# One opening block, input splits inside the streams that read them, and a single sigmoid stream

**Profiler page.** How to read it: one execution, slowest core, us unless ns; L and a number is a source line. 1 busy time by engine, 2 the same in 40 slices (tenths; PEclk the granted TensorE clock), 3 DMA queues, 4 the chain that set the end, 5 groups by cost and what they waited for, 6 DMA issues and landing times. The chain is left out here.

```text
span 4188.5 us, 60600 instructions
## 1 busy us (share of the span) xinstructions
PE 3723.1 (89%) x25774; PEld 3305.2 (79%) x25774; DVE 2038.7 (49%) x1984; ACT 1763.3 (42%) x1711; POOL 1663.8 (40%) x663
## 2 busy tenths in 40 slices
PE   7788888799999998787888799999998889979988
PEld 6787787688888887676878688888887788878777
DVE  4545532555555555544533555554555433244454
ACT  4415333544443444415343544444445324544433
POOL 0425555399990000324556299993000124540000
PEclk9999999899999999998989899999999979999999
DMA  5413334477774554413334477775554623335543
GB/s 169 140 52 107 113 116 142 153 231 238 235 238 171 181 190 131 141 52 96 106 118 131 138 238 234 240 235 176 191 181 159 201 63 106 121 103 186 165 151 121
DMA packets 380589, 655.51 MB, mean 157 GB/s; under 512 B 14912, under 2 KB 191952, under 8 KB 379504
## 3 DMA queue, kind: packets, MB, share of 16 engines
q1 hardware_dynamic: 365488, 598.24, 43.7%
q0 software_dynamic: 14912, 54.53, 3.8%
HBM read 645.37 MB, written 6.29 MB: 156 GB/s over the span
## 5 line engine op out<-in xcount | busy, mean ns | idle before, releaser
L213 PE MATMUL ps<-x_parts,w_hi 128*128 128x512 f32 x6160 | 2195.5, 401 | 120.7 <-ACTq L419 43.1
L184 ACT ACTIVATE w_hi<-weight_ring 128x2048 fp32r<-128x2048 f32 (+1 forms) x564 | 1065.8, 1890 | 1627.2 <-PE ps L214 1085.9
L214 PE MATMUL ps<-x_parts,w_lo 128*128 128x256 f32 x6160 | 1734.7, 282 | 0.0
L213 PEld LDWEIGHTS ps<-x_parts,w_hi 128*128 128x128 f32 x6160 | 1171.2, 190 | 418.9 <-issue 53.0
L192 DVE TENSOR_TENSOR w_lo<-weight_ring,w_hi 128x2048 fp32r<-128x2048 f32 x392 | 959.7, 2448 | 1073.7 <-ACT w_hi L184 1073.7
L192 POOL TENSOR_TENSOR w_lo<-weight_ring,w_hi 128x2048 fp32r<-128x2048 f32 (+1 forms) x172 | 792.5, 4611 | 1432.0 <-ACT w_hi L184 1431.9
L214 PEld LDWEIGHTS ps<-x_parts,w_lo 128*128 128x128 f32 x6160 | 1177.0, 191 | 0.0
L538 PE MATMUL ps<-x_parts,w_hi 128*128 128x256 f32 x2592 | 791.0, 305 | 138.7 <-POOL w_lo L192 76.2
L539 PE MATMUL ps<-x_parts,w_hi 128*128 128x256 f32 x2592 | 754.6, 291 | 0.0
L540 PE MATMUL ps<-x_parts,w_lo 128*128 128x256 f32 x2592 | 753.3, 291 | 0.0
L538 PEld LDWEIGHTS ps<-x_parts,w_hi 128*128 128x128 f32 x2592 | 519.5, 200 | 173.5 <-POOL w_lo L192 94.8
(11 more groups left out here) (389 smaller groups left out, 2639.5 us busy)
## 6 DMA issues: line engine op xcount, KB each, us to landing
weight_ring<-in_w_in SPq DMA_DIRECT2D x212, 1024.0 KB, 5.2
weight_ring<-in_w_ffn_gate SPq DMA_DIRECT2D x88, 1024.0 KB, 5.3
weight_ring<-in_w_ffn_up SPq DMA_DIRECT2D x88, 1024.0 KB, 5.3
weight_ring<-in_w_ffn_down SPq DMA_DIRECT2D x88, 1024.0 KB, 5.2
spare<-in_w_ada POOLq DMA_DIRECT2D x96, 512.0 KB, 4.4
weight_ring<-in_w_out SPq DMA_DIRECT2D x32, 768.0 KB, 4.8
weight_ring<-in_w_out SPq DMA_DIRECT2D x24, 1024.0 KB, 5.1
weight_ring<-in_w_br_a SPq DMA_DIRECT2D x8, 1024.0 KB, 5.1
```

The costliest lines, as they stand in the source:

```text
L184: core.nc.scalar.activation(core.w_hi[:, g % 2, at], core.ring[:, (self.start + g) % RING, at], ACT.Copy)\
L213: mm(out, hi, core.x_parts[:, x, :, :].rearrange("p a t -> p (a t)"), start=first, stop=False)
L214: return mm(out[:, 0:T], lo, core.x_hi[:, x, :], start=False, stop=last)
```

**Timings so far.**

| what | value |
|---|---|
| time, median of three runs | 4196.0 us |
| time of the profiled execution | 4190.33 us |
| span of the profile | 4188.5 us |
| TensorE busy | 3723.1 us (89%) |
| VectorE busy | 2038.7 us (49%) |
| ScalarE busy | 1763.3 us (42%) |
| GpSimd busy | 1663.8 us (40%) |
| DMA traffic: mean; first 40th of the span; highest 40th | 157; 169; 240 GB/s |
| SyncE begins to issue the last opening transfer | 10.63 us, for 2.43 us |
| lower-bound stage, first to last instruction | 13.52 to 17.04 us |

**Computes.**

```python
def first_block(x, ...):
    lb_cum = jnp.cumsum(jax.nn.softmax(hgrn_lb_logits.astype(jnp.float32), axis=0), axis=0)
    lower_bounds = lb_cum - lb_cum[0]
    h = x
    for l in range(DEPTH):
        u = rms_norm(h, norm_pre_mix[l])
        p = (u @ w_in[l]).astype(jnp.float32)
        ...
        mixed = jnp.concatenate([o_ret, o_hgrn, o_ml, o_rw], axis=-1).astype(h.dtype) @ w_out[l]
        h = h + rms_norm(mixed, norm_post_mix[l])
        ...

def hybrid_layer(x, ...):
    ...
    ya = (oa * jax.nn.silu(za.astype(F32))).astype(x.dtype) @ w_br_a
    yb = (ob * jax.nn.silu(zb.astype(F32))).astype(x.dtype) @ w_br_b
    merged = jax.nn.sigmoid(ma) * ya + jax.nn.sigmoid(mb) * yb
    out = merged @ w_out
    return x + (gate[:, None, :] * rms_norm_2(out, g_post)).astype(x.dtype)
```

**Patch.** The first stage of loads is dissolved: the first stream's Block issues them itself (`inputs`), in another order (a piece of the constants, the input, the vectors, two slabs, the other constants, two slabs). In that first Block VectorE instead of ScalarE multiplies by the norm's weight, and the high part of slab 0 is made before the root. The lower-bound stage becomes an object `Bounds`, whose steps are issued beside the last slabs of the same stream. `Split` makes an input's high and low parts inside the stream that reads it, quarter by quarter, in three places (`out_ret` of each layer, `br_a`, `out`). The two sigmoid projections, which are adjacent in columns and in destination, become one stream.

```diff
@@ -277,6 +277,8 @@
                 self.split_next(eng, part, after)
+            if self.beside is not None and i is None:
+                self.beside(eng, part, self.n_slabs - 1 - g)
             if g % self.slabs == self.slabs - 1:
@@ -359,11 +361,11 @@
-    def run(self, after=None, ahead=RING, pool=None, moves=None, lead=None, post=None):
+    def run(self, after=None, ahead=RING, pool=None, moves=None, lead=None, post=None, inputs=None, beside=None):
...
         slabs, trips = self.slabs, self.trips
-        self.post = post
+        self.post, self.beside = post, beside
         self.begin(after)
@@ -371,6 +373,8 @@
             def _(sp):
+                if inputs is not None:
+                    inputs(sp)
                 self.prefetch(sp)
@@ -765,29 +769,66 @@
-def split_stage(core, sources, add=None, x0=0):
+def split_stage(core, src, x0):
     nc = core.nc
-    high, summed = core.sig("x_high"), core.sig("normed")
-    src = [x[:, n:n + 4, :] for x in sources for n in range(0, x.shape[1], 4)]
+    high = core.sig("x_high")
+    quarters = range(0, src.shape[1], 4)
     with nc.Block() as block:
...
         def _(act):
-            for q, x in enumerate(src):
-                if add is not None:
-                    act.wait_ge(*summed.at(q + 1))
-                nc.scalar.activation(core.x_hi[:, x0 + 4 * q:x0 + 4 * q + 4, :], x, ACT.Copy).then_inc(*high.up())
+            for n in quarters:
+                nc.scalar.activation(core.x_hi[:, x0 + n:x0 + n + 4, :], src[:, n:n + 4, :], ACT.Copy).then_inc(*high.up())
...
         def _(dve):
-            if add is not None:
-                for q, x in enumerate(src):
-                    nc.vector.tensor_tensor(x, x, add[:, 4 * q:4 * q + 4, :], ALU.add).then_inc(*summed.up())
-            for q, x in enumerate(src):
+            for q, n in enumerate(quarters):
                 dve.wait_ge(*high.at(q + 1))
-                nc.vector.tensor_tensor(core.x_lo[:, x0 + 4 * q:x0 + 4 * q + 4, :], x, core.x_hi[:, x0 + 4 * q:x0 + 4 * q + 4, :].bitcast(F32),
-                                        ALU.subtract)
+                nc.vector.tensor_tensor(core.x_lo[:, x0 + n:x0 + n + 4, :], src[:, n:n + 4, :],
+                                        core.x_hi[:, x0 + n:x0 + n + 4, :].bitcast(F32), ALU.subtract)
     core.end()
+class Split:
+    def __init__(self, m, sources, add=None):
+        self.m, self.add = m, add
+        self.src = [x[:, n:n + 4, :] for x in sources for n in range(0, x.shape[1], 4)]
+        self.high, self.normed, self.ready = m.sig("x_high"), m.sig("normed"), m.sig("x_ready")
+    def pe(self, pe):
+        pass
+    def act(self, act, stream, first_split):
+        m = self.m
+        for q, x in enumerate(self.src):
+            if self.add is not None:
+                act.wait_ge(*self.normed.at(q + 1))
+            m.nc.scalar.activation(m.x_hi[:, 4 * q:4 * q + 4, :], x, ACT.Copy).then_inc(*self.high.up())
+            if q == 0:
+                for g in range(first_split, 2):
+                    stream.high(act, g)
+    def dve(self, dve, stream, first_split):
+        m, tt, n = self.m, self.m.nc.vector.tensor_tensor, len(self.src)
+        def add(q):
+            if self.add is not None and q < n:
+                tt(self.src[q], self.src[q], self.add[:, 4 * q:4 * q + 4, :], ALU.add).then_inc(*self.normed.up())
+        add(0)
+        for q, x in enumerate(self.src):
+            add(q + 1)
+            at = slice(4 * q, 4 * q + 4)
+            dve.wait_ge(*self.high.at(q + 1))
+            tt(m.x_lo[:, at, :], x, m.x_hi[:, at, :].bitcast(F32), ALU.subtract).then_inc(*self.ready.up())
+            if q == 0:
+                for g in range(first_split, 2):
+                    stream.low(dve, g)
@@ -799,9 +840,10 @@
     c = {}
+    c["ones"] = np.ones((P, P))
+    c["eps"] = np.tile(np.array([[EPS, LN_EPS, np.pi / 2, 0.0]]), (P, 1))
     c["ident"] = np.eye(P)
     c["head_ones"] = (head[:, None] == head[None, :])
-    c["ones"] = np.ones((P, P))
@@ -822,7 +864,6 @@
     c["eye_pair"] = (i[:, None] % HD == np.arange(HD)[None, :])
-    c["eps"] = np.tile(np.array([[EPS, LN_EPS, np.pi / 2]]), (P, 1))
     small = list(c)
@@ -1054,7 +1095,9 @@
-        if post is not None:
+        if post is None:
+            pe.wait_ge(*self.landed["ones"].all())
+        else:
             total(0, [post.acc[:, 0, :]], True, False)
@@ -1079,7 +1122,7 @@
             else:
-                act.wait_ge(*self.landed[q].all())
+                act.wait_ge(*self.landed["x"][q].all())
             nc.scalar.activation(self.squared(q), m.h[:, QUARTERS[q], :], ACT.Square).then_inc(*self.squares.up())
@@ -1111,22 +1154,24 @@
             return
-        square(0)
-        scale(0)
-        square(1)
-        scale(1)
-        square(2)
-        square(3)
-        scale(2)
+        for q in range(4):
+            square(q)
+            if post is not None and q < 2:
+                scale(q)
+        if post is None:
+            stream.high(act, 0)
+            act.wait_ge(*self.landed["ones"].all())
+        else:
+            scale(2)
         act.wait_ge(*self.sums.at(n + 1))
         root_mean(m, m.ps[:, 1, 0:T], self.inv[:, 1, :], D).then_inc(*self.root.up())
-        scale(3)
-        if first_split == 0:
-            stream.high(act, 0)
-        high(0)
         if post is None:
             stream.high(act, 1)
-        for q in range(1, 4):
+        else:
+            scale(3)
+            if first_split == 0:
+                stream.high(act, 0)
+        for q in range(4):
             high(q)
@@ -1183,6 +1228,13 @@
+        if post is None:
+            dve.wait_ge(*self.landed["vectors"].all())
+            for q in range(4):
+                dve.wait_ge(*self.landed["x"][q].all())
+                for k in range(4 * q, 4 * q + 4):
+                    ins = nc.vector.tensor_scalar(self.x[:, k, :], m.h[:, k, :], self.weight[:, k:k + 1], None, ALU.mult)
+                ins.then_inc(*self.scaled.up())
         dve.wait_ge(*self.root.at(n + 1))
@@ -2294,28 +2346,36 @@
-def lower_bounds_stage(m, logits, one_less, log_odds, log_lb):
...
+class Bounds:
+    def __init__(self, m, logits, one_less, log_odds, log_lb):
+        self.m, self.logits, self.one_less, self.log_odds, self.log_lb = m, logits, one_less, log_odds, log_lb
+        t = m.flat(S_AT, 8 * GT).rearrange("p (a b) -> p a b", b=GT)
+        self.e, self.top, self.s, self.inv, self.lb = t[:, 0:2, :], t[:, 2, :], t[:, 3, :], t[:, 4, :], t[:, 5, :]
+        self.shifted, self.exps, self.bounds, self.logs = m.sig("shifted"), m.sig("decay_ready"), m.sig("lora_in"), m.sig("log_part")
+    def act(self, act, left):
+        fn, e = self.m.nc.scalar.activation, self.e
+        if left == 5:
+            act.wait_ge(*self.shifted.at(1))
+            fn(e, e, ACT.Exp).then_inc(*self.exps.up())
+        elif left == 3:
+            act.wait_ge(*self.bounds.at(1))
+            fn(self.log_odds, self.one_less, ACT.Ln)
+            fn(self.log_lb, self.s, ACT.Ln).then_inc(*self.logs.up())
+    def dve(self, dve, left):
+        nc, step = self.m.nc, self.m.dve_step
+        tt, e, top, s, inv, lb, logits = nc.vector.tensor_tensor, self.e, self.top, self.s, self.inv, self.lb, self.logits
+        if left == 6:
             done(dve, tt(top, logits[0], logits[1], ALU.max), step)
             tt(e[:, 0, :], logits[0], top, ALU.subtract)
-            done(dve, tt(e[:, 1, :], logits[1], top, ALU.subtract), shifted)
-            dve.wait_ge(*exps.at(1))
+            tt(e[:, 1, :], logits[1], top, ALU.subtract).then_inc(*self.shifted.up())
+        elif left == 4:
+            dve.wait_ge(*self.exps.at(1))
             done(dve, tt(s, e[:, 0, :], e[:, 1, :], ALU.add), step)
@@ -2324,10 +2384,13 @@
             nc.vector.tensor_scalar(s, lb, 2.0 ** -63, None, ALU.max)
-            done(dve, nc.vector.tensor_scalar(one_less, lb, -1.0, 1.0, ALU.mult, ALU.add), bounds)
+            nc.vector.tensor_scalar(self.one_less, lb, -1.0, 1.0, ALU.mult, ALU.add).then_inc(*self.bounds.up())
+        elif left == 2:
+            dve.wait_ge(*self.logs.at(1))
+            tt(self.log_odds, self.log_odds, self.log_lb, ALU.subtract)
+    def __call__(self, eng, part, left):
+        (self.act if part == "high" else self.dve)(eng, left)
@@ -2342,7 +2405,7 @@
-def first_block(m, a, after, landed, following, late):
+def first_block(m, a, after, landed, following, inputs):
@@ -2351,7 +2414,7 @@
     one_less, log_odds, log_lb = (m.bounds[:, n, :] for n in range(3))
-    lower_bounds_stage(m, [vec(0, "hgrn_lb_logits"), vec(1, "hgrn_lb_logits")], one_less, log_odds, log_lb)
+    bounds = Bounds(m, [vec(0, "hgrn_lb_logits"), vec(1, "hgrn_lb_logits")], one_less, log_odds, log_lb)
     starts = (0, 2048, 4096, 6160)
@@ -2370,7 +2433,8 @@
             if first:
-                sp.wait_ge(*late.all())
+                sp.wait_ge(*landed["consts"].all())
+                sp.wait_ge(*landed["second"].all())
             else:
```

(58 more changed lines are left out.)

**Estimate beforehand.** Matmuls set the pace inside streams, unchanged; TensorE idles at six stage boundaries. Gains 7.5 + 6.5 + 3.7 + 6 + 3 = 26.7 us, taken from 4196, give 4169 us, range 4160 to 4183 us.

**Effect.** The edit hardly moved the run time (-0.39%).

The changed kernel took 4178.03 us (median of 11 runs, 4167.95 to 4184.41) against 4196.0 us (11 runs, 4184.62 to 4202.67): ratio 0.9961, 95% interval 0.9949 to 0.9973, so 16.4 us less by the ratio, with 11.3 to 21.4 us in the interval. The profiled execution is one of the longer ones, 4183.72 us with a span of 4181.5 us, only 7.0 us under the profile of before.

A forecast was written before the change was run, and what follows sets the result against it.

The forecast's parts named there:

- Opening: Kernel start: input squared quarter by quarter as it lands, first weight product near 29.5 us instead of 36.97, 7.5 us gained.
- Sigmoid seam: Between the two sigmoid streams: 12.13 us pass over the seam against 5.66 us per slab; one stream gains 6.5 us.
- Split before br_a: Input split ahead of br_a: TensorE's 10.0 us wait shrinks to a bare seam plus first quarter's parts, about 3.7 us gained.
- Split and sum before out: Ahead of out: of 13.5 us waiting some 7.5 us remain, for one addition, one high and one low part; 6 us gained.
- each loses a stage boundary, 1.5 us: The two out_ret streams, already splitting one quarter only: each loses a stage boundary worth 1.5 us, 3 us together.
- The strongest way to the other side: First slab, vectors and later splits come so late that seams wait more than they save: near 4206 us; slower, chance 0.02.

**Why the prediction was right in its direction and in two of its five terms.**

The prediction was 4169 us, 27 us under before, faster with a chance of 0.93; measured were 4178.03 us and a ratio of 0.9961 (0.9949 to 0.9973), 11.3 to 21.4 us less. The main cause of the gain is that the first square no longer waits until every transfer is issued and the lower-bound stage is over: it starts at 5.12 us instead of 17.47 us, the first weight product 11.45 us earlier, and the kernel before with the new opening alone ran at 0.9982 (0.9970 to 0.9994) of its time. The second cause is the input splits inside the streams that read them: alone they gave 0.9975 (0.9960 to 0.9990). These two ratios do not rank the causes; the starts inside the profiles do, 11.2 us for the opening and 9.3 us for the splits. The main cause of the shortfall is the merged sigmoid stream, which alone gave 0.9998 (0.9985 to 1.0011).

- *Opening, 7.5 us forecast: right in kind, too small.* The prediction had the input land by 11 to 14 us, from the 169 to 240 GB/s of the slices of a page of the profile, and the first slab 4 to 5 us after it. These slices are averages over 105 us of what the kernel asked for, not what the queues can move: the same profile of before, read over its first 20 us alone, shows 377 to 467 GB/s in every half microsecond from 4.5 us on. The squares of the four quarters started at 5.12, 6.38, 7.67 and 8.96 us, each released by its transfer: 0.52 MB every 1.28 us, some 410 GB/s, and slab 0 was there at 12.13 us. So the first product came at 25.52 us and not 29.5 us. With the transfers in their old order, but still issued inside the first Block, it came at 28.00 us. With the weighting back on ScalarE and slab 0's copy behind the root it came at 29.93 us, so the earlier start brings 7.0 of the 11.45 us and these two moves 4.4 us. From the first square to the first product 20.4 us pass, where it had been 19.5 us before and is 24.6 us without the two moves: waits on transfers now lie in between, and the root's table load, hidden before, costs its 1.28 us behind the wait for TensorE's sums. So the whole gain here is the earlier first square, and the two moves keep it. The lower bounds did fit beside the last slabs: 11.2 us of the gain are still there at the next stage.
- *Sigmoid seam, "one stream takes this away: 6.5 us": this step failed.* The seam did vanish, but the prediction took the slabs' pace inside the stream as unchanged. With one longer stream, ScalarE's turns are a loop of three, and each turn carries two table loads. Six loads of 1.28 us stand where two had stood, three of them behind the wait for VectorE's sum instead of before it, three ahead of the copy of a slab. TensorE waited six times for a late low part, 4.8 us in all, where it had waited once, 0.6 us, and the stretch took 191.5 us against 192.4 us. With the loop written out for ScalarE and VectorE one load was left and the stretch took 186.0 us: the forecast 6.5 us (192.4 less 186.0 is 6.4 us) was there to be had, and the kernel ran at 4168.12 us. The functions are the same in both, so five of the six loads come from the loop and not from what the functions need. The Trainium skill, page "ScalarE: Activation LUTs", section "Table sets: the hidden batching unit", says that cheap functions such as copy are in every table set. The one load in the written-out stream, with copies running after the sigmoid's load, agrees. The same page, section "What ACT_TABLE_LOAD costs", gives about 1283 ns for a load and about 1380 ns of drain with it. The trace agrees on the load, 1.28 us; of the drain nothing shows in the loop's rows, where a load begins 0.02 us after the sigmoid ahead of it and the copy follows 0.02 us after that load (3818.53 us). The trace of before could have warned of the loads. The first layer's feed-forward stream, a loop of ten turns, has two loads in each, and TensorE waits there sixteen times for a late low part. The rows are of the kernel before, two loads of one turn and the waits of the stream:

```profile
862.94 1.28 ACT L184 ACT_TABLE_LOAD   x1 [2.79 <-PE ps L214]
...
883.86 1.28 ACT L334 ACT_TABLE_LOAD   x1
...
PE ps L213 <- DVE w_lo L192: 10.4, 16, 1.0
```

- *Split before br_a, 3.7 us: nearly right.* TensorE's wait fell from 10.0 to 6.3 us, as forecast. From the last eviction of the stream before to the first slab used, it was 17.8 us and became 14.8 us, 3.0 us less: the first slab itself took 8.50 us instead of 7.87 us, with a granted clock of 0.66 instead of 0.72 in the mean, between its levels of 1.2 and 2.4 GHz.
- *Split and sum before out, 6 us: right.* TensorE's wait fell from 13.5 to 7.6 us, where 7.5 us had been forecast, and slab 0 was used 6.1 us sooner.
- *out_ret, "each loses a stage boundary, 1.5 us": this step failed.* The 1.5 us stood on no row. The wait before it was 5.1 us and became 4.9 us, and slab 0 was used 0.1 us sooner. In the kernel before, the low part ended at 748.09 us and TensorE began at 748.63 us, 0.54 us over the boundary; inside one Block the same step takes 0.14 us (739.22 to 739.36 us). So the boundary costs 0.4 us, not 1.5 us, and the new Block reaches its first split later than the old stage did (ScalarE idle 2.00 us before it instead of 1.85 us). With one quarter to split there is nothing to overlap.

The sum by terms came out as 11.2 + 0.9 + 3.0 + 6.1 + 0.2 = 21.4 us against 26.7 us. It came that near partly by luck: the seam, the split before br_a and out_ret fell short by 9.1 us, and the opening, sized too small from the wrong rate, gave back 3.7 us of it. The whole ratio's middle is 16.4 us, and 21.4 us is the edge of its interval; where the two profiles differ beyond these places, they differ by the pace told of below, and no experiment ties that to the change.

The strongest way to the other side, that input and vectors land late behind one another, did not happen: the vectors were there at 9.43 us and VectorE's sixteen weightings were over 3.7 us before the root.

**What to carry to other kernels.**

Let the first stage start on the first operand that has landed: a leading stage that only issues transfers and waits costs its whole issue time. A seam is worth its wait only where work can be overlapped in it; with a single piece to convert, moving it inside the stream gained 0.1 us. When streams with a table function are merged or put into a longer loop, look first at a loop of the old kernel that mixes copies with such a function, and count its table loads: here they return in every turn. Look also at where each one stands. In the idle time ahead of a wait it costs nothing, as with the sigmoid's load before (3789.94 us) and in the feed-forward loop (883.86 us); behind the wait it costs 1.28 us, as with the sigmoid's load in the longer loop (3793.78 us) and with the root's in the new opening, which is in no loop (16.09 us).

**What the runs showed of the hardware.**

The pace of a slab has two values for the same instructions. In out, before the change, ScalarE's copies follow TensorE every 5.55 us, and after it every 5.65 us; the granted clock of both stretches is 1.00, the level of 2.4 GHz, and the DMA share 0.57 and 0.56:

```profile
4087.46 1.92 ACT L184 ACTIVATE w_hi<-weight_ring 128x2048 fp32r<-128x2048 f32 x1 [3.63 <-PE ps L214]
4093.01 1.92 ACT L184 ACTIVATE w_hi<-weight_ring 128x2048 fp32r<-128x2048 f32 x1 [3.63 <-PE ps L214]
```

are of before, and of after

```profile
4084.61 1.92 ACT L184 ACTIVATE w_hi<-weight_ring 128x2048 fp32r<-128x2048 f32 x1 [3.75 <-PE ps L214]
4090.26 1.93 ACT L184 ACTIVATE w_hi<-weight_ring 128x2048 fp32r<-128x2048 f32 x1 [3.73 <-PE ps L214]
```

In other stages it is the other way round, and between 1700 and 3650 us the distance of the two profiles wanders from 15 us to nothing at places that the change does not touch. 0.1 us on each of 160 of the 564 slabs is as much as the whole change, and 29 runs of the kernel before spread over 27 us (4182.72 to 4209.9 us). TensorE's busy time shows the same thing: 3723.1 us before and 3740.4 us after, for 25774 matmuls in both. The kernel before with only the sigmoid streams merged tells how large this gets where no code differs: its code is that of before until those streams, and at the place that the profile of before reaches at 3312 us it is 6.6 us behind. What sets the pace was not found. One profile against another therefore says little on the total; the differences inside a seam say much.
